# Expert weights w13 laid out by partition: loads of 8 KB rows instead of 4 KB pairs

**Profile.** One profiled execution on the slowest core, in us unless ns is written; L12 is line 12 of the kernel. 1 busy time (PEld: TensorE's weight loads), 2 busy tenths in 40 slices (PEclk: granted clock), 3 DMA queues, 4 the chain that ended last, 5 costly groups with the idle time before them and its releaser, 6 DMA issues. The chain is left out here.

```text
span 2571.5 us, 53565 instructions
## 1 busy us (share of the span) xinstructions
PE 2368.7 (92%) x22387; PEld 1887.6 (73%) x22387; DVE 1672.3 (65%) x2471; ACT 1103.7 (43%) x1933; POOL 781.9 (30%) x511
## 2 busy tenths in 40 slices
PE   4999999999997999999989899998999997999896
PEld 2777777788886888888878766666777885677664
DVE  4744568975663565666567567666886887677664
ACT  3311133344432555556455455555122221577664
POOL 2222244554451445435313300001210000345453
PEclk8999999999998998899999899999999997999998
DMA  7234334434434232332044431102756446899995
GB/s 307 98 129 146 126 125 139 150 132 151 148 142 170 56 102 70 88 98 77 20 149 116 118 86 33 31 23 77 255 175 230 164 138 228 304 347 336 340 350 156
DMA packets 191072, 394.06 MB, mean 153 GB/s; under 512 B 39856, under 2 KB 105168, under 8 KB 181872
## 3 DMA queue, kind: packets, MB, share of 16 engines
q1 hardware_dynamic: 164336, 291.12, 34.3%
q10 hardware_dynamic: 13536, 62.92, 6.1%
q0 software_dynamic: 12960, 36.59, 5.1%
HBM read 294.57 MB, written 106.48 MB: 156 GB/s over the span
## 5 line engine op out<-in xcount | busy, mean ns | idle before, releaser
L99 PE MATMUL ps_in<-h_t_low,w_in_high 128*128 128x512 f32 x960 | 381.2, 397 | 0.0
L100 PE MATMUL ps_in<-h_t_high,w_in_low 128*128 128x512 f32 x960 | 374.2, 390 | 0.0
L101 PE MATMUL ps_in<-h_t_high,w_in_high 128*128 128x512 f32 x960 | 373.9, 389 | 0.0
L99 PEld LDWEIGHTS ps_in<-h_t_low,w_in_high 128*128 128x128 f32 x960 | 180.2, 188 | 47.7 <-issue 9.3
L1269 POOL TENSOR_TENSOR wkv_levels<-wkv_nt,level_mask 128x1024 f32<-128x1024 f32 x60 | 140.5, 2359 | 238.5 <-ACT wkv_nt L1214 238.5
L101 PEld LDWEIGHTS ps_in<-h_t_high,w_in_high 128*128 128x128 f32 x960 | 180.2, 188 | 38.0
L100 PEld LDWEIGHTS ps_in<-h_t_high,w_in_low 128*128 128x128 f32 x960 | 180.4, 188 | 34.9
L508 ACT COPY p_row<-ps_in 128x512 f32<-128x512 f32 x72 | 42.1, 589 | 288.3 <-PE ps_in L101 250.6
L330 POOL CAST w_in_high<-w_in_tile 128x1024 fp32r<-128x1024 f32 x40 | 47.3, 1182 | 342.7 <-PE ps_in L101 341.2
L3002 POOL TENSOR_TENSOR row_gate<-row_gate,latents_then_v 128x1024 f32<-128x1024 f32 x34 | 82.3, 2421 | 174.4 <-ACT row_gate L3193 174.4
L2243 POOL TENSOR_TENSOR fin_y<-fin_y 128x1024 f32<-128x1024 f32 x6 | 16.4, 2725 | 362.1 <-DMA fin_y<-wkv_y 362.1
(11 more groups left out here) (432 smaller groups left out, 6270.0 us busy)
## 6 DMA issues: line engine op xcount, KB each, us to landing
merged_t<-in_w SPq DMA_DIRECT2D x36, 1024.0 KB, 35.0
w_now<-in_w SPq DMA_DIRECT2D x30, 1024.0 KB, 37.1
w_tile<-in_w ACTq DMA_DIRECT2D x30, 1024.0 KB, 8.7
wkv_in<-front_area SPq DMA_DIRECT2D x24, 1024.0 KB, 5.1
w_in_tile<-in_w_in SPq DMA_DIRECT2D x40, 512.0 KB, 3.7
front_area<-in_w_ada SPq DMA_DIRECT2D x8, 2048.0 KB, 9.3
p_t<-p_mixed ACTq DMA_DIRECT2D x24, 512.0 KB, 3.3
gates<-p_mixed ACTq DMA_DIRECT2D x16, 768.0 KB, 4.0
```

The lines of the kernel that those rows point to most:

```text
L99: nc.tensor.matmul(out, w[0], x[1], start=start, stop=False)
L100: nc.tensor.matmul(out, w[1], x[0], start=False, stop=False)
L101: return nc.tensor.matmul(out, w[0], x[0], start=False, stop=stop)
```

**Starting point.**

| what | before |
|---|---|
| time, median of 3 runs | 2572.93 us (2569.58 to 2577.2) |
| profiled execution, its own time | 2573.25 us |
| its span in the profile | 2571.5 us |
| TensorE busy in the span | 2368.7 us (92%) |
| VectorE, ScalarE, GpSimd busy | 65%, 43%, 30% |
| mean granted clock of TensorE | 0.969 |
| DMA in the span | 394.06 MB in 191072 packets |
| DMA from 2190 to 2571 us | 116.14 MB in 29064 packets |

**Computes.**

```python
def expert_block(args):
    xblk, e = args                                  # xblk (128, 1024)
    gt, up = jnp.split(xblk @ w13[e], 2, axis=-1)   # w13[e] (1024, 512)
    return (jax.nn.silu(gt) * up) @ w2[e]           # w2[e]  (256, 1024)
```

**Modification.** The host stores w13 by partition: for each expert 128 rows of 16 KB, in which the eight chunks of 2 KB of that partition follow each other. A half is then 8 KB of each such row, and lands in the 8 KB of the slot that it fills, as before. Both places that load w13 use the new form. The number of loads, their sizes, their order and their waits are the same.

```diff
-def chunk_pairs(slot, h):
-    return slot[:, DF // 2 * h:DF // 2 * h + DF // 2].rearrange("p (a b) f -> p a (b f)", b=2)
...
                 for h in range(2):
-                    sp.dma_start(chunk_pairs(w13_slot(merged, n), h), dram["w13"][expert_of(n + 1), 2 * h:2 * h + 2].rearrange("a p x -> p a x")).then_inc(consts["w13_in"][n][h], 16)
+                    sp.dma_start(w13_slot(merged, n)[:, DF // 2 * h:DF // 2 * h + DF // 2], dram["w13"][expert_of(n + 1), :, DF // 2 * h:DF // 2 * h + DF // 2]).then_inc(consts["w13_in"][n][h], 16)
...
-                src = dram["w13"][bass.ds(e, 1), 2 * h:2 * h + 2].rearrange("a b p x -> p (a b) x")
-                sp.dma_start(chunk_pairs(w13_at[slot(t, b)], h), src).then_inc(w13_in[slot(t, b)][h], 16)
+                at = w13_at[slot(t, b)]
+                src = dram["w13"][bass.ds(e, 1), :, ks(h)].rearrange("a p k f -> p (a k) f")
+                sp.dma_start(at[:, ks(h)], src).then_inc(w13_in[slot(t, b)][h], 16)
...
-    out["w13"] = np.ascontiguousarray(one["w13"].reshape(EXPERTS, DF // 2, 2, P, -1).transpose(0, 1, 3, 2, 4)).reshape(EXPERTS, DF // 2, P, -1)
+    out["w13"] = np.ascontiguousarray(one["w13"].reshape(EXPERTS, DF, P, -1).transpose(0, 2, 1, 3))
```

**Estimate beforehand.** The prediction took full DMA engines to bound the expert stage, with TensorE's 10.01 us a block as floor. Quicker w13 (-5 us) and a later first gather (+1.5 us) summed to -3.5 us: 2569.5 us, range 2563 to 2577.

**Outcome.** About level: a run takes 0.47% more time than it did.

| what | before | after |
|---|---|---|
| time, median of 20 runs each | 2573.91 us | 2586.3 us |
| ratio of after to before | | 1.0047, 95% interval 1.0034 to 1.006 |
| profiled execution, its own time | 2573.25 us | 2583.98 us |
| its span | 2571.5 us | 2582.1 us |
| third to last block of experts, in the profile | 325.18 us | 334.97 us |

A forecast was written before the change was run, and what follows sets the result against it.

The forecast's parts named there:

- late w13 cost 7.4 us over 24 blocks: Expert stage, TensorE: 24 blocks took 247.76 us instead of 240.3; more than about 7.4 us could hardly be won.
- w13 would move at 25.1 GB/s for each busy engine instead of 23.4: w13 loads, expert stage: at the w2 queue's rate, 60.73 MB would need 11 us less of a full set of engines.
- 5 us of the relief of w13 would reach the end: Expert stage: half to three quarters of the gain from quicker w13 loads counted, -5 us.
- the first gather would land 1.5 us later: First gather of rows, 9.36 us on the chain of waits: its 4 KB packets wait for 8 KB w13 packets, +1.5 us.
- The way to slower that it named: Expert stage: 8 KB packets no quicker per byte, gathers, scatters and w2 wait longer, about 2582 us; slower by over 0.3%: 0.12.

**Why the prediction was wrong.**

The main cause, as the runs show it: larger w13 packets take a larger part of DMA engines that were already full, so the loads that have a deep stock are served early and the transfers that have none come late. (Stock means w13 halves that are loaded ahead of the block that needs them. A gather fetches a block's rows, and a row-add adds its result to the output; both go through GpSimd's queue and have two buffers.) With 8 KB packets w13 lands in 16.4 us instead of 36.1, gathers in 18.0 instead of 11.9 and row-adds in 14.8 instead of 9.3, and TensorE waits for gathered rows from 2253 us on, 24 times for 27.7 us in all, at about 11.15 us a block instead of 10.01. With 4 KB packets late w13 cost 17.5 us, and with 8 KB packets late rows cost 27.3: over the expert blocks 9.8 us more, of the 10.6 by which the profiled span grew. That it is the packet size was shown by taking the two halves of the change apart: the new rows read in 4 KB packets gave 0.9991 of the time before with gathers at 12.2 us, and 8 KB packets from contiguous DRAM gave 1.0046 with gathers at 18.0 us.

Why the loss could not be mended at the gathers: from 2310 to 2500 us the DMA engines are full with either size (busy share 1.00, 338 GB/s before and 352 after). Issuing each gather ahead of the row-add held the full pace for four blocks more and then left it near 11.2 us, with the row-adds on the chain in place of the gathers (landing 20.1 us), and the time at 1.0026 of the time before (0.2% under the change, with intervals that overlap). With 4 KB packets the shortage falls on w13, which stands up to six blocks ahead: TensorE runs at full pace until 2362 us while that stock is used up. With 8 KB packets w13 keeps its stock (its queue waits 246.7 us for VectorE's split to free a slot instead of 62.8), and the stock is still there when the loads end: the last half lands 48 us ahead of the last weighing of gates, where it was 10 us before, and the last blocks run at 10.01 us beside DMA engines that are busy for 0.58 of the time (2520 to 2560 us). Two runs bear on this. With the loads held back by three blocks, so that three blocks of stock are gone, the 4 KB kernel lost 10.3 us of expert time, as much as the change costs, and the 8 KB kernel 2.1 us. But what was forecast for them from this account missed: no change with 4 KB packets, and a gain with 8 KB, which came out at 1.0071. In both the DMA engines also stood partly idle at the start (busy 0.89 and 0.82 from 2213 to 2260 us, where they were full without the hold), so the runs price the stock and do not show how it could be put to use at 8 KB. That the full engines set 11.2 us a block is read from the busy share and from that pace staying when the order of the transfers changed; taking DMA work away was not tried.

Point by point:

- The prediction said that late w13 cost 7.4 us over 24 blocks, and took that as the most that could be won. Those were 23 blocks: 247.8 - 23 x 10.01 = 17.5 us. A count of blocks was wrong by one, and with it the loss by 10 us. That did not turn the sign, but the 7.4 us that served as the bound of the gain was false.
- It said that w13 would move at 25.1 GB/s for each busy engine instead of 23.4, worth 11 us. It moved at 24.2, worth 60.73 MB x (1/23.4 - 1/24.2) / 16 = 5.4 us. The 25.1 was the rate of the w2 queue beside 4 KB neighbours, and that queue fell to 24.3 itself. The direction was right and the size half: by the packet records of the trace, 2310 to 2500 us, w13's median packet took 159 ns at 4 KB and 309 at 8 KB.
- It said that 5 us of the relief of w13 would reach the end. This is the step that failed. The waits for w13 did go, wholly, but the end of the expert stage did not move with them: it was taken that relief of w13 is relief of TensorE, and not that another queue pays. Before, a gather issued at 2297.75 us landed 11.6 us later, and TensorE took up its rows at 2312.32: 2.9 us to spare. The change lengthened the median gather by 6.1. What came in place of -5 us was 9.8 us more over the expert blocks.
- It said that the first gather would land 1.5 us later, 9.36 us becoming about 10.9. It landed in 11.36, 2.0 us later, and 1.1 us of that was left at the third block. Right in kind. The sum did not apply the same rule to the other gathers, which is where the time was.
- The way to slower that it named, gathers and w2 waiting longer beside packets that are hardly quicker, is what happened in the main, at 2586 us where it said 2582. Its chance of 0.12 was far too low, and w2, which landed 1.8 us later, held up nobody in the waits of 2215 to 2550 us.

The Trainium skill, "DMA: Bandwidth & Descriptors", section "Queues, rings and completion order", states that each DMA engine goes round the queue rows that have work, a packet at a time. The runs agree in this: with the same bytes in packets twice as large, w13 landed sooner and the other queues later (gathers 18.0 us instead of 11.9), and with 4 KB packets from the same rows the gathers were back at 12.2. The section puts a typical packet at about 9 to 17 descriptors; the runs do not show what the engine takes as one packet, only that the shares moved with the size of the single piece, 4 or 8 KB, which the profile counts as one.

**What to carry to other kernels.**

Where DMA engines are full, the packet size of one queue is also its share against the others, so before enlarging packets ask which queue has stock to wait with and which has only a buffer or two. In this kernel it paid to let the deep queue be the weak one: its stock was worth time where it was used up when the work ended (10.3 us for three blocks with 4 KB packets) and little where it was not (2.1 us with 8 KB). And a wait that a change removes is a gain only if the next one behind it, here the gather with 2.9 us to spare, does not move in.

**What the runs showed of the hardware that was not expected.**

A w13 packet of 8 KB took nearly twice as long as one of 4 KB (309 and 159 ns, medians), and doubling it brought w13's queue 3% more bytes for each busy engine (24.2 GB/s instead of 23.4). 16 KB rows in DRAM, read in halves, moved no slower than contiguous megabytes (landing 16.4 and 15.8 us). Under full engines the order of gather and row-add in one queue did not do the same at both sizes: with the gather first it landed in 7.6 us instead of 11.9 beside 4 KB packets, but in 18.2 instead of 18.0 beside 8 KB packets, while the row-add became later in both (11.0 instead of 9.3, and 20.1 instead of 14.8).
